# Second attention: scores as three single-pass products of split queries and keys

## Chip, cores and metric

One core of one Trainium2 chip runs the whole program in one launch. The metric is the device time of an execution in microseconds. Five engines matter: PE (TensorE, matrix products; its weight loads are listed as PEld), DVE (VectorE), ACT (ScalarE), POOL (GpSimd) and SP (SyncE, here only a queue of weight transfers). Each engine works through its own list of instructions in order, and the lists meet at semaphores.

## What is computed

Two transformer blocks follow each other over 256 tokens of width 2048. The first has a SwiGLU feed-forward part, a state-space branch beside a dilated attention, an output product, and a second feed-forward part. The second block projects the tokens and 256 context tokens with a wide `w_in`, runs a matrix LSTM branch and an attention branch on the result, gates both and merges them through three more products. Only the scores of the second block's attention are changed:

```python
def attend_blocks(q, k_all, v_all):          # q (B,S,16,128), k/v (B,512,4,128)
    ...
        s = jnp.einsum('bqkgd,btkd->bkgqt', qblk, k_all).astype(jnp.float32) * scale
        p = jax.nn.softmax(s, axis=-1).astype(v_all.dtype)
        return jnp.einsum('bkgqt,btkd->bqkgd', p, v_all)
```

There are 16 query heads, four to a key head; 256 queries and 512 keys (context and tokens), head width 128. Everything is float32.

## The kernel before

**The stream.** All large products run as one stream of weight chunks, 512 KB each (256 input rows by 512 output columns). SP loads a chunk into one of four raw slots; ACT rounds it to a single-pass format (`round_chunk`, line 242, `w_hi`); DVE subtracts to get the residue (`rest_chunk`, line 249, `w_lo`); PE forms three products per tile in `block_product`: rounded by rounded (L301), residue of the weights (L302) and residue of the activations (L303), 12 matmuls of 128x512 per chunk. Loading needs the residue of four chunks earlier; rounding chunk c on ACT needs PE to have used chunk c-4. So ACT and DVE stand up to four chunks ahead of PE.

**Work between chunks.** `stream_pe` and `stream_split` call a function once per chunk. On PE this tick comes after the chunk's product; on ACT and DVE tick j comes before the rounding or the residue of chunk j+4, in the same instruction list. `spread` turns ticks into steps at an even rate: after `skip` ticks, step s runs when `state * steps // chunks` exceeds s. The attention of the second block has 39 steps (`ATT2_STEPS`) over the 64 chunks of the jobs `x_z` and `x_ga` with 24 ticks skipped (`A2_AT`); step s falls at tick s+25. The ticks before belong to the preparation of queries and keys (`xq_step_...`). The rate is fixed by the chunks; nothing reorders the lists at run time.

**The steps.** Step s computes one score tile: head s//2, half s%2 of the queries, against all 512 keys, into one of three banks of `pst` (L2857). DVE takes the row maximum of it in step s (L2900, L2902). In step s+1 ACT takes the exponential in place (L2876) and DVE transposes 32x32 blocks into `a2_blocks` (L2888). Per head 16 transfers carry the blocks into `a2_keys`, twelve issued by POOL (L2911), four by ACT in every odd step; a head's blocks are reused two heads later, so DVE waits for the transfers of head h-2 before it transposes head h. In step s+6 PE multiplies by the values, eight records of 128x128 into one bank (L2868, `a2_out`), and DVE fetches that bank into `ob` one step after that (L2894, L2896, `a2_fetched`); PE waits for the fetch of the previous output before it writes the next.

**What comes before.** Keys are stored transposed in `keys_t`. The queries are scaled, turned in 32x32 blocks by DVE, and carried into `qb_t` by POOL in four parts, q00, q01, q10 and q11 (`carry_pool`, line 868, 16 transfers each): the first digit is the group of eight heads, the second the half of the tokens. A part is issued when the part before has landed. PE waits for q01 at step 0 and for q11 at step 16. In the last block of the job `x_z` and at its end, ACT applies Silu to gates (`gated_act`, L2640) and DVE multiplies (L2655); ACT loads another table for Silu than for the exponential.

Of the kernel before, what the change touches and what calls it, by code (L numbers as in the profile page):

```python
# [42 lines left out]
F32 = mybir.dt.float32  # L43
F32R = mybir.dt.float32r
ALU = mybir.AluOpType
ACT = mybir.ActivationFunctionType
X_AXIS = mybir.AxisListType.X

P = 128
SEQ = 256  # L50
D = 2048
KT = D // P
# [17 lines left out]
NH_B, NKV_B, HD_B = 16, 4, 128  # L70
# [45 lines left out]
def build(nc, A, out):  # L116
    ctx = ExitStack()
    with ctx:
        def sem(name):
            return ctx.enter_context(nc.semaphore(name))  # L120
# [3 lines left out]
        def at(name, shape, dt=F32, offset=None):  # L124
            size = 4 * int(np.prod(shape[1:]))
            if offset is None:
                offset = top[0]
                top[0] += -(-size // 32) * 32
            assert offset + size <= 229344, (name, offset, size)
            return nc.alloc_sbuf_tensor_at(name, shape, dt, offset=offset)  # L130
# [26 lines left out]
        stage0_dscale = top[0]  # L157
# [12 lines left out]
        stage0 = top[0]  # L170


        r = Region(stage0)
# [12 lines left out]
        pst = ctx.enter_context(nc.psum_tensor("pst", [P, 4, BLK], F32))  # L186
# [7 lines left out]
        tt_turned, tt_hi, tt_lo, pst_evac = sem("tt_turned"), sem("tt_hi"), sem("tt_lo"), sem("pst_evac")  # L194
# [12 lines left out]
        blocks_turned, blocks_moved = sem("blocks_turned"), sem("blocks_moved")  # L207
# [330 lines left out]
        ROW_PAIRS = KT // 2  # L538
# [321 lines left out]
        MOVED_UP_TO = {part: (i + 1) * MOVED for i, (part, _) in enumerate(CARRIED)}  # L860
# [257 lines left out]
        def job(name):  # L1118
            nch, nb = next((n, b) for j, n, b in JOBS if j == name)
            return AT[name] + (nch, nb)  # L1120
# [82 lines left out]
        def spread(step, eng, steps, *names, skip=0, parts=1, early=None, tail=0):  # L1203

            chunks = sum(job(name)[2] * job(name)[3] for name in names) * parts - skip - tail
            state = [-skip, 0]

            def between():
                if early is not None:
                    early(eng, state[0] + skip)  # L1210
                state[0] += 1
                while state[1] < min(state[0] * steps // chunks, steps):
                    step(eng, state[1])
                    state[1] += 1
            return between


        r = Region(stage0)
# [23 lines left out]
        r = Region(r.o)  # L1242
        par_ = r("ssm_par", [P, 22, ST])
        mod_ring_top = 224128
# [9 lines left out]
        r = Region(mix_x)  # L1254
# [713 lines left out]
        top2 = stage0 + 4 * (2 * FT * SEQ + 4 * BLK)  # L1968
        r = Region(top2)
# [2 lines left out]
        conv_w, conv_b = r("conv_w_sb", [P, KT, 3]), r("conv_b_sb", [P, KT])  # L1972
        gate_sel, b_if_col = r("gate_sel", [P, 4 * NH_A]), r("b_if_col", [P, 1])
        mh_col = r("mh_col", [P, KT])
        q_gain, k_gain = r("q_gain", [P, HD_B]), r("k_gain", [P, HD_B])
        rope = r("rope_sb", [P, 2, 2, 2, 32])
        rows_top = r.o
# [13 lines left out]
        r = Region(stage0)  # L1991
        keys_t, vals = r("keys_t", [P, NKV_B, 2 * SEQ]), r("vals", [P, 4, NKV_B * HD_B])
        area1 = r.o
        q_c, k_c = r("q_c", [P, NH_A, SEQ]), r("k_c", [P, NH_A, SEQ])
        area2 = r.o
# [7 lines left out]
        r = Region(area1)  # L2003
# [5 lines left out]
        r = Region(area5)  # L2009
# [6 lines left out]
        r = Region(area5)  # L2016
# [10 lines left out]
        qb_t, sg_b = at("qb_t", [P, NH_B, SEQ], offset=area2), at("sg_b", [P, 2, D], offset=area2)  # L2027
        ob = at("ob", [P, 2, D], offset=area4)
        r = Region(area5 + 4 * 2 * NKV_B * HD_B)
# [6 lines left out]

        a2_blocks = at("a2_blocks", [P, 2, 4, 2, 4, 32], offset=area5)
        a2_keys = [at(f"a2_keys{n}", [P, 2 * 4, P], offset=o) for n, o in enumerate((-(-r.o // 64) * 64, top2, mod_ring_top))]
        assert -(-r.o // 64) * 64 + 4096 <= top2

        ha_t, ob_t = at("ha_t", [P, KT, SEQ], offset=area3), at("ob_t", [P, KT, SEQ], offset=area4)
# [26 lines left out]
        def carry_rows_pool(pool, part, dst, src):  # L2068
# [5 lines left out]
        r = Region(area4)  # L2074
        ln_w_row, ln_b_row = r("ln_w_row", [P, D]), r("ln_b_row", [P, D])
        r = Region(area5)
# [14 lines left out]
        hn_sq, hn_ms, hn_root, hn_turnable, hn_turned, hn_stored = (  # L2091
            sem("hn_" + n) for n in ("sq", "ms", "root", "turnable", "turned", "stored"))
        gate_ready = sem("gate_ready")
        q_scaled, q_gained = sem("q_scaled"), sem("q_gained")
        a2_scores, a2_max, a2_probs, a2_turned, a2_out, a2_fetched = (
            sem("a2_" + n) for n in ("scores", "max", "probs", "turned", "out", "fetched"))
# [4 lines left out]
        M_, A_, S_ = ALU.mult, ALU.add, ALU.subtract  # L2101
# [573 lines left out]
        QH = NH_B // 2  # L2675
# [94 lines left out]
        TURN_BANKS = (0, 2, 4)  # L2770
# [62 lines left out]
        NQ = 2 * NH_B  # L2833
        SCALE_B = HD_B ** -0.5
        A2_LAG = 6
        A2_AT = 24
        ATT2_STEPS = NQ + A2_LAG + 1
# [3 lines left out]
        def attention2_spread(step, eng, keys):  # L2841

            def early(eng, n):
                if n < 32:
                    keys()
            return spread(step, eng, ATT2_STEPS, "x_z", "x_ga", skip=A2_AT, early=early)

        def attention2_step_pe(pe, s):
            if s == 0:
                pe.wait_ge(hn_stored, TURN_BANKS[2])  # L2850
            if s in (0, 2 * QH):
                pe.wait_ge(blocks_moved, MOVED_UP_TO["q%d1" % (s // (2 * QH))])
            if s < NQ:
                if s >= 3:
                    pe.wait_ge(a2_turned, s - 2)
                head, h = s // 2, s % 2
                pe.matmul(pst[:, s % 3, :], qb_t[:, head, h * P:(h + 1) * P], keys_t[:, head // 4, :],  # L2857
                          start=True, stop=True).then_inc(a2_scores, 1)
            u = s - A2_LAG
            if 0 <= u < NQ:  # L2860
                head, h = u // 2, u % 2
                for queue in range(2):
                    pe.wait_ge(a2_moved[queue][head % 2], A2_MOVED[queue] * (head // 2 + 1))
                if u >= 1:
                    pe.wait_ge(a2_fetched, u)
                kv = head // 4
                for b in range(4):
                    mm = pe.matmul(pst[:, 3, 0:HD_B], a2_keys[head % 3][:, 4 * h + b, :],  # L2868
                                   vals[:, b, kv * HD_B:(kv + 1) * HD_B], start=b == 0, stop=b == 3)
                mm.then_inc(a2_out, 1)  # L2870

        def attention2_step_act(act, s):
            u = s - 1
            if 0 <= u < NQ:
                act.wait_ge(a2_max, u + 1)
                act.activation(pst[:, u % 3, :], pst[:, u % 3, :], ACT.Exp, scale=SCALE_B,  # L2876
                               bias=row2[:, 0, u:u + 1], accum_out=row2[:, 1, u:u + 1]).then_inc(a2_probs, 1)
            if s >= 3 and s % 2 == 1 and s // 2 - 1 < NH_B:
                attention2_move(act, s // 2 - 1, 0)

        def attention2_step_dve(dve, s):
            u = s - 1
            if 0 <= u < NQ:
                head, h = u // 2, u % 2
                dve.wait_ge(a2_probs, u + 1)
                for queue in range(2) if head >= 2 else ():
                    dve.wait_ge(a2_moved[queue][head % 2], A2_MOVED[queue] * (head // 2))
                dve.transpose(a2_blocks[:, head % 2, :, h, :, :].rearrange("p d b c -> p b d c"),  # L2888
                              pst[:, u % 3, :].rearrange("p (b d c) -> p b d c", b=4, d=4)).then_inc(a2_turned, 1)
            u = s - A2_LAG - 1  # L2890
            if 0 <= u < NQ:
                head, h = u // 2, u % 2
                dve.wait_ge(a2_out, u + 1)
                steps.did(dve.reciprocal(row2[:, 2, u:u + 1], row2[:, 1, u:u + 1]))  # L2894
                steps.settle()
                dve.tensor_scalar(ob[:, h, head * HD_B:(head + 1) * HD_B], pst[:, 3, 0:HD_B],  # L2896
                                  row2[:, 2, u:u + 1], None, M_).then_inc(a2_fetched, 1)
            if s < NQ:
                dve.wait_ge(a2_scores, s + 1)
                steps.did(dve.tensor_reduce(row2[:, 2, s:s + 1], pst[:, s % 3, :], X_AXIS, ALU.max))  # L2900
                steps.settle()
                dve.tensor_scalar(row2[:, 0, s:s + 1], row2[:, 2, s:s + 1], -SCALE_B, None, M_).then_inc(a2_max, 1)  # L2902

        def attention2_move(eng, head, queue):

            eng.wait_ge(a2_turned, 2 * head + 2)
            if head >= 3:
                eng.wait_ge(a2_out, 2 * head - 4)
            for g in A2_GROUPS[queue]:
                for d in range(4):  # L2910
                    eng.dma_start(a2_keys[head % 3][32 * d:32 * d + 32, :, 32 * g:32 * g + 32],  # L2911
                                  a2_blocks[32 * g:32 * g + 32, head % 2, d, :, :, :].rearrange("p h b c -> p (h b) c")
                                  ).then_inc(a2_moved[queue][head % 2], 16)
# [449 lines left out]
```

## Time and profile before

| | |
|---|---|
| median of 3 runs | 3134.54 us (3131.03 to 3136.06) |
| profiled execution, its own time | 3132.38 us |
| its span, first to last instruction | 3130.6 us |
| mean granted TensorE clock | 0.998 |
| PE busy | 3106.1 us, 99% |
| DVE busy | 2141.5 us, 68% |
| ACT busy | 1464.7 us, 47% |
| POOL busy | 696.0 us, 22% |
| first score starts (in the span) | 2512.98 us |
| last output of the stage starts | 2674.14 us |

Busy shares are means over the whole span; the stage of the change is the stretch from about 2500 to 2680 us. Matmuls are pipelined, so the duration in a row is longer than the time until the next may start; differences of starts give the cost. Brackets at the end of a timeline row give the idle time before it and what ended it; `xN` merges N like instructions that follow each other.

### The profile page before, as it was taken

The numbers are of one execution on the slowest core, as the hardware profiler recorded it, in microseconds if no ns is written. First come the engines' busy times: TensorE is split into PE (matmuls) and PEld (weight loads), VectorE is DVE, ScalarE is ACT, GpSimd is POOL, SyncE is SP. The second block draws the span as 40 slices with busy tenths as digits, with TensorE's granted clock in tenths as the row PEclk, the third lists the DMA queues.
The fourth block names the chain that finished last, engine by engine and source line by source line (L and its number), as shares of the span: only waits on it lengthen the run. The fifth ranks groups of instructions, "written<-read, shape, count | busy, mean of one in ns | idle before, by whom it ended". The sixth has DMA issues, their size and how long they took to land.

```text
span 3130.6 us, 41593 instructions
## 1 busy us (share of the span) xinstructions
PE 3106.1 (99%) x14828; PEld 2561.6 (82%) x14828; DVE 2141.5 (68%) x2588; ACT 1464.7 (47%) x1805; POOL 696.0 (22%) x1079
## 2 busy tenths in 40 slices
PE   9999999999999999999999999999999999999998
PEld 8888888888777888888888888888888877888886
DVE  6888875556887568888786664655666866555556
ACT  5444444445337444444443545545455554445443
POOL 1111107947660001111012001000000577110000
PEclk9999999999999999999999999999999999999999
DMA  8999986555443679999888557546866677777754
GB/s 259 293 312 305 294 273 215 195 190 197 148 142 107 201 241 295 299 299 313 261 285 274 194 185 211 181 136 178 173 153 188 209 189 176 207 209 211 226 185 150
DMA packets 440029, 685.53 MB, mean 219 GB/s; under 512 B 137352, under 2 KB 145808, under 8 KB 439232
## 3 DMA queue, kind: packets, MB, share of 16 engines
q1 hardware_dynamic: 384176, 567.21, 56.3%
q0 software_dynamic: 38288, 114.15, 14.6%
q10 hardware_dynamic: 17408, 2.10, 0.5%
q8 instruction: 96, 1.57, 0.2%
q14 instruction: 61, 0.50, 0.0%
HBM read 647.93 MB, written 2.10 MB: 208 GB/s over the span
## 4 chain that ended last, share of the span: by engine, by line
PE 95%; DVE 2%; ACT 1%; POOL 1%; DMA 0%; issue 0%; SPq 0%; ACTq 0%; DVEq 0%; POOLq 0%
PE acc L301 24%; PE acc L303 24%; PE acc L302 24%; PE acc L1057 3%; PE pst L1057 2%; PE pst L1059 2%; PE acc L1059 2%; PE pst L1058 2%; PE acc L1058 2%; PE pst L2868 1%; PE pst L2547 1%; PE pst L2857 1%; DVE w_lo L249 1%; POOL a_keys L2911 0%; PE pst L1687 0%; PE pst L2380 0%
## 5 line engine op out<-in xcount | busy, mean ns | idle before, releaser
L249 DVE TENSOR_TENSOR w_lo<-w_raw,w_hi 128x1024 fp32r<-128x1024 f32 x1059 | 1312.0, 1246 | 813.7 <-ACT w_hi L242 806.0
L242 ACT ACTIVATE w_hi<-w_raw 128x1024 fp32r<-128x1024 f32 x1059 | 1120.4, 1060 | 1453.1 <-PE acc L303 1115.9
L301 PE MATMUL acc<-w_hi,act_hi 128*128 128x512 f32 (+1 forms) x3360 | 1318.8, 393 | 2.4 <-DVE act_lo L401 1.5
L303 PE MATMUL acc<-w_hi,act_lo 128*128 128x512 f32 (+1 forms) x3360 | 1302.1, 388 | 0.0
L302 PE MATMUL acc<-w_lo,act_hi 128*128 128x512 f32 (+1 forms) x3360 | 1301.5, 387 | 0.0
L301 PEld LDWEIGHTS acc<-w_hi,act_hi 128*128 128x128 f32 x3360 | 631.4, 188 | 133.1 <-issue 5.9
L303 PEld LDWEIGHTS acc<-w_hi,act_lo 128*128 128x128 f32 x3360 | 631.1, 188 | 127.8
L302 PEld LDWEIGHTS acc<-w_lo,act_hi 128*128 128x128 f32 x3360 | 631.6, 188 | 124.6 <-issue 1.4
L733 POOL DMA_DIRECT2D mod_ring<-in_w_mod x160 | 113.8, 711 | 972.0 <-DVE pst L753 772.0
L753 DVE SCALAR_TENSOR_TENSOR pst<-mod_ring,c_act,pst 128x512 f32<-128x512 f32 x285 | 214.5, 753 | 5.4
L1057 PE MATMUL acc<-w_hi,g_hi 128*128 128x512 f32 x344 | 134.3, 390 | 0.2 <-DVE g_lo L877 0.2
L1057 PE MATMUL pst<-w_hi,g_hi 128*128 128x512 f32 x344 | 134.3, 390 | 0.0
L1059 PE MATMUL pst<-w_hi,g_lo 128*128 128x512 f32 x344 | 133.9, 389 | 0.0
L1059 PE MATMUL acc<-w_hi,g_lo 128*128 128x512 f32 x344 | 133.9, 389 | 0.0
L1058 PE MATMUL acc<-w_lo,g_hi 128*128 128x512 f32 x344 | 133.8, 389 | 0.0
L1058 PE MATMUL pst<-w_lo,g_hi 128*128 128x512 f32 x344 | 133.8, 389 | 0.0
L2911 POOL DMA_DIRECT2D a_keys<-a_blocks x192 | 110.3, 583 | 34.6 <-DVE a_blocks L2888 25.5
L2520 POOL DMA_DIRECT2D m_bc<-m_rows x16 | 8.6, 541 | 404.7 <-DVE g_col L2316 284.1
L1057 PEld LDWEIGHTS acc<-w_hi,g_hi 128*128 128x128 f32 x344 | 64.6, 188 | 14.1 <-DVE g_lo L877 0.6
L1059 PEld LDWEIGHTS acc<-w_hi,g_lo 128*128 128x128 f32 x344 | 64.6, 188 | 13.5
L1059 PEld LDWEIGHTS pst<-w_hi,g_lo 128*128 128x128 f32 x344 | 64.6, 188 | 13.4
L1058 PEld LDWEIGHTS pst<-w_lo,g_hi 128*128 128x128 f32 x344 | 64.6, 188 | 13.3
(473 smaller groups left out, 2511.9 us busy)
## 6 DMA issues: line engine op xcount, KB each, us to landing
w_raw<-in_w_in SPq DMA_DIRECT2D x400, 512.0 KB, 4.0
w_raw<-in_ffn_w_down SPq DMA_DIRECT2D x168, 512.0 KB, 4.3
w_raw<-in_ffn_w_gate SPq DMA_DIRECT2D x160, 512.0 KB, 4.9
w_raw<-in_ffn_w_up SPq DMA_DIRECT2D x160, 512.0 KB, 6.3
mod_ring<-in_w_mod POOLq DMA_DIRECT2D x160, 512.0 KB, 5.8
w_raw<-in_w_out SPq DMA_DIRECT2D x64, 512.0 KB, 4.2
w_raw<-in_w_branch_a SPq DMA_DIRECT2D x32, 512.0 KB, 3.8
w_raw<-in_w_branch_b SPq DMA_DIRECT2D x32, 512.0 KB, 4.5
```

Source lines behind the costliest of these rows:

```text
L242: act.activation(weight_tiles(s)[0], w_raw[:, s % SLOTS, :], ACT.Copy).then_inc(w_hi_done, 1)
L249: dve.tensor_tensor(lo, w_raw[:, s % SLOTS, :], hi.bitcast(F32), ALU.subtract).then_inc(w_lo_done, 1)
L301: pe.matmul(o, xh, wh, start=k == 0, stop=False)
L302: pe.matmul(o, xh, wl, start=False, stop=False)
L303: mm = pe.matmul(o, xl, wh, start=False, stop=k == 2 * nch - 1)
L733: pool.dma_start(mod_ring[int(n >= 8 * MOD_PASSES["ffn2"])][n % 2][:].rearrange("p (k n) -> p k n", k=2), cols(A["w_mod_2"], 2 * (n % 8), ...
L753: ins = dve.scalar_tensor_tensor(out=part, in0=w, scalar=c, in1=part, op0=ALU.mult, op1=ALU.add)
L1057: pe.matmul(o, gh, wh, start=k == 0, stop=False)
L1058: pe.matmul(o, gh, wl, start=False, stop=False)
L1059: mm = pe.matmul(o, gl, wh, start=False, stop=k == FT - 1)
L2547: pe.matmul(o, decay[:, n % 2, st, th * P:(th + 1) * P], va[:, st, head, :], start=j == 0, stop=False)
L2911: eng.dma_start(a2_keys[head % 3][32 * d:32 * d + 32, :, 32 * g:32 * g + 32], a2_blocks[32 * g:32 * g + 32, head % 2, d, :, :, :].rearrang ...
```

## The change

Queries and keys are each split, as the weights of the stream are, into a rounded part and a residue, and a score becomes three single-pass products into the same bank instead of one float32 product. ACT rounds (`a2_hi_act`), DVE subtracts (`a2_lo_dve`). A step -1 is put in ahead of step 0: the spread starts one tick earlier and has one step more. Step -1 splits key head 0 and query head 0; after that query head n is split in step 2n-2 (even steps 0 to 28) and key head n in step 8n-4 (steps 4, 12, 20), each at the end of its step on ACT and on DVE. ACT, in step -1, waits for the stored keys and for all four parts of the queries. PE waits for the residue of the head's queries before each score, and its own two waits for the query parts are gone. The residues are written over `qb_t` and `keys_t`; the rounded parts have two buffers each.

```diff
--- before.py
+++ after.py
@@ -1972,6 +1972,7 @@
         conv_w, conv_b = r("conv_w_sb", [P, KT, 3]), r("conv_b_sb", [P, KT])
         gate_sel, b_if_col = r("gate_sel", [P, 4 * NH_A]), r("b_if_col", [P, 1])
         mh_col = r("mh_col", [P, KT])
+        gains_top = r.o
         q_gain, k_gain = r("q_gain", [P, HD_B]), r("k_gain", [P, HD_B])
         rope = r("rope_sb", [P, 2, 2, 2, 32])
         rows_top = r.o
@@ -2036,6 +2037,11 @@
 
         a2_blocks = at("a2_blocks", [P, 2, 4, 2, 4, 32], offset=area5)
         a2_keys = [at(f"a2_keys{n}", [P, 2 * 4, P], offset=o) for n, o in enumerate((-(-r.o // 64) * 64, top2, mod_ring_top))]
+        q_hi = at("q_hi", [P, 2, SEQ], F32R, offset=stage0_dscale)
+        q_lo = at("q_lo", [P, NH_B, SEQ], F32R, offset=area2)
+        k_hi = [at(f"k_hi{n}", [P, 2 * SEQ], F32R, offset=o) for n, o in enumerate((top2 + 4096, gains_top))]
+        k_lo = at("k_lo", [P, NKV_B, 2 * SEQ], F32R, offset=stage0)
+        assert gains_top + 4 * 2 * SEQ <= mod_ring_top and top2 + 4096 + 4 * 2 * SEQ <= gains_top - 4 * KT
         assert -(-r.o // 64) * 64 + 4096 <= top2
 
         ha_t, ob_t = at("ha_t", [P, KT, SEQ], offset=area3), at("ob_t", [P, KT, SEQ], offset=area4)
@@ -2843,19 +2849,54 @@
             def early(eng, n):
                 if n < 32:
                     keys()
-            return spread(step, eng, ATT2_STEPS, "x_z", "x_ga", skip=A2_AT, early=early)
+            return spread(lambda eng, s: step(eng, s - 1), eng, ATT2_STEPS + 1, "x_z", "x_ga", skip=A2_AT - 1, early=early)
+
+        def a2_split_at(s):
+
+            if (s + 4) % 8 == 0 and 1 <= (s + 4) // 8 < NKV_B:
+                yield "k", (s + 4) // 8
+            if s == -1:
+                yield "k", 0
+                yield "q", 0
+            elif s % 2 == 0 and s // 2 + 1 < NH_B:
+                yield "q", s // 2 + 1
+
+        def a2_split_of(head):
+            return head + 2 + min((head + 1) // 4, NKV_B - 1)
+
+        SPLIT_BEFORE = 3 * ROW_PAIRS
+        A2_SPLIT = [part for s in range(-1, ATT2_STEPS) for part in a2_split_at(s)]
+
+        def a2_hi_act(act, s):
+            for kind, n in a2_split_at(s):
+                if (kind, n) == ("k", 0):
+                    act.wait_ge(hn_stored, TURN_BANKS[2])
+                    act.wait_ge(blocks_moved, MOVED_UP_TO["q11"])
+                if n >= 2:
+                    act.wait_ge(a2_scores, 8 * n - 8 if kind == "k" else 2 * n - 2)
+                dst, src = (k_hi[n % 2][:], keys_t[:, n, :]) if kind == "k" else (q_hi[:, n % 2, :], qb_t[:, n, :])
+                act.activation(dst, src, ACT.Copy).then_inc(tt_hi, 1)
+
+        def a2_lo_dve(dve, s):
+            for kind, n in a2_split_at(s):
+                dve.wait_ge(tt_hi, SPLIT_BEFORE + A2_SPLIT.index((kind, n)) + 1)
+                dst, src, hi = ((k_lo[:, n, :], keys_t[:, n, :], k_hi[n % 2][:]) if kind == "k" else
+                                (q_lo[:, n, :], qb_t[:, n, :], q_hi[:, n % 2, :]))
+                dve.tensor_tensor(dst, src, hi.bitcast(F32), S_).then_inc(tt_lo, 1)
 
         def attention2_step_pe(pe, s):
-            if s == 0:
-                pe.wait_ge(hn_stored, TURN_BANKS[2])
-            if s in (0, 2 * QH):
-                pe.wait_ge(blocks_moved, MOVED_UP_TO["q%d1" % (s // (2 * QH))])
-            if s < NQ:
+            if 0 <= s < NQ:
+                if s == 0:
+                    pe.wait_ge(hn_stored, TURN_BANKS[2])
                 if s >= 3:
                     pe.wait_ge(a2_turned, s - 2)
                 head, h = s // 2, s % 2
-                pe.matmul(pst[:, s % 3, :], qb_t[:, head, h * P:(h + 1) * P], keys_t[:, head // 4, :],
-                          start=True, stop=True).then_inc(a2_scores, 1)
+                pe.wait_ge(tt_lo, SPLIT_BEFORE + a2_split_of(head))
+                qh, ql = q_hi[:, head % 2, h * P:(h + 1) * P], q_lo[:, head, h * P:(h + 1) * P]
+                kh, kl = k_hi[head // 4 % 2][:], k_lo[:, head // 4, :]
+                pe.matmul(pst[:, s % 3, :], qh, kh, start=True, stop=False)
+                pe.matmul(pst[:, s % 3, :], qh, kl, start=False, stop=False)
+                pe.matmul(pst[:, s % 3, :], ql, kh, start=False, stop=True).then_inc(a2_scores, 1)
             u = s - A2_LAG
             if 0 <= u < NQ:
                 head, h = u // 2, u % 2
@@ -2877,6 +2918,7 @@
                                bias=row2[:, 0, u:u + 1], accum_out=row2[:, 1, u:u + 1]).then_inc(a2_probs, 1)
             if s >= 3 and s % 2 == 1 and s // 2 - 1 < NH_B:
                 attention2_move(act, s // 2 - 1, 0)
+            a2_hi_act(act, s)
 
         def attention2_step_dve(dve, s):
             u = s - 1
@@ -2895,11 +2937,12 @@
                 steps.settle()
                 dve.tensor_scalar(ob[:, h, head * HD_B:(head + 1) * HD_B], pst[:, 3, 0:HD_B],
                                   row2[:, 2, u:u + 1], None, M_).then_inc(a2_fetched, 1)
-            if s < NQ:
+            if 0 <= s < NQ:
                 dve.wait_ge(a2_scores, s + 1)
                 steps.did(dve.tensor_reduce(row2[:, 2, s:s + 1], pst[:, s % 3, :], X_AXIS, ALU.max))
                 steps.settle()
                 dve.tensor_scalar(row2[:, 0, s:s + 1], row2[:, 2, s:s + 1], -SCALE_B, None, M_).then_inc(a2_max, 1)
+            a2_lo_dve(dve, s)
 
         def attention2_move(eng, head, queue):
```

## Rows read from the trace of the kernel before

**Rows 1.** The page's busy times: us (share of the span) and instructions of each engine.
```profile
PE 3106.1 (99%) x14828; PEld 2561.6 (82%) x14828; DVE 2141.5 (68%) x2588; ACT 1464.7 (47%) x1805; POOL 696.0 (22%) x1079
```

**Rows 2.** Waits from 2500 to 2680: us in total, times, longest.
```profile
ACT w_hi L242 <- PE acc L303: 70.6, 34, 4.1
```

**Rows 3.** Timeline of PE, one later step: start us, us, line, tiles.
```profile
2559.70 0.39 PE L301 MATMUL acc<-w_hi,act_hi 128*128 128x512 f32 x1
...
2561.06 1.02 PE L2857 MATMUL pst<-keys_t,qb_t 128*128 128x512 f32 x2
2561.92 1.05 PE L2868 MATMUL pst<-vals,a_keys 128*128 128x128 f32 x8
2562.73 0.48 PE L301 MATMUL acc<-w_hi,act_hi 128*128 128x512 f32 x1
...
2565.56 1.02 PE L2857 MATMUL pst<-keys_t,qb_t 128*128 128x512 f32 x2
```

**Rows 4.** Timeline of PE, steps 0 and 1.
```profile
2512.98 1.02 PE L2857 MATMUL pst<-keys_t,qb_t 128*128 128x512 f32 x2
...
2516.60 1.02 PE L2857 MATMUL pst<-keys_t,qb_t 128*128 128x512 f32 x2
```

**Rows 5.** Timeline of POOL from 2485 to 2540.
```profile
2502.85 6.90 POOL L868 DMA_DIRECT2D qb_t<-qb_nat  x12 [4.21 <-DMA qb_t<-qb_nat]
2514.78 2.30 POOL L868 DMA_DIRECT2D qb_t<-qb_nat  x4 [5.03 <-issue]
2522.80 13.78 POOL L2911 DMA_DIRECT2D a_keys<-a_blocks  x24 [5.71 <-DVE a_blocks L2888]
```

**Rows 6.** DMA issues, 2515.0 to 2515.5, then 2517.0 to 2517.5; last: us to landing.
```profile
qb_t<-qb_nat POOLq DMA_DIRECT2D x2, 32.0 KB, 1.9
...
qb_t<-qb_nat POOLq DMA_DIRECT2D x1, 32.0 KB, 3.5
```

**Rows 7.** Timeline of ACT: roundings of chunks 27 and 29.
```profile
2507.80 1.06 ACT L242 ACTIVATE w_hi<-w_raw 128x1024 fp32r<-128x1024 f32 x1 [1.66 <-PE acc L303]
...
2513.24 1.06 ACT L242 ACTIVATE w_hi<-w_raw 128x1024 fp32r<-128x1024 f32 x1 [1.66 <-PE acc L303]
```

**Rows 8.** Groups by line and form: busy us, mean ns of one.
```profile
L404 DVE TENSOR_TENSOR ob_lo<-ob_t,ob_hi 128x256 fp32r<-128x256 f32 x16 | 6.7, 418 | 0.0
...
L386 ACT ACTIVATE ob_hi<-ob_t 128x256 fp32r<-128x256 f32 x16 | 6.4, 400 | 0.0
...
L2194 DVE TENSOR_TENSOR act_lo<-ux_t,act_hi 128x512 fp32r<-128x512 f32 x8 | 5.4, 683 | 0.0
...
L2189 ACT ACTIVATE act_hi<-ux_t 128x512 fp32r<-128x512 f32 x8 | 4.9, 615 | 0.0
```

**Rows 9.** Timeline of all engines from 2533 to 2542.3.
```profile
2533.29 0.72 DVE L2888 STREAM_TRANSPOSE a_blocks<-pst 128x512 f32<-128x512 f32 x1 [2.31 <-DMA a_keys<-a_blocks]
...
2536.54 1.28 ACT L2640 ACT_TABLE_LOAD   x1
...
2540.16 0.66 ACT L2876 ACTIVATE pst<-pst,row 128x512 f32<-128x512 f32 x1
...
2541.76 0.35 DVE L2896 TENSOR_SCALAR ob<-pst,row 128x128 f32<-128x128 f32 x1
...
2542.26 0.35 PE L2868 MATMUL pst<-vals,a_keys 128*128 128x128 f32 x1 [2.00 <-DMA a_keys<-a_blocks]
```

**Rows 10.** Windows of 1 us: busy us of each engine, then PEclk, DMA, GB/s.
```profile
2543.00:2544.00 1.00, 1.00 (x6) 0.90 (x5) 1.00 (x2) 0.71 (x2) 0.71 (x2) 0.53 0.43 75
...
2546.00:2547.00 1.00, 1.00 (x5) 0.82 (x4) 0.00 (x0) 0.00 (x0) 1.00 (x3) 0.77 0.86 330
```

**Rows 11.** The same at the end of the span.
```profile
3123.00:3124.00 1.00, 0.00 (x0) 0.00 (x0) 0.96 (x3) 0.00 (x0) 0.00 (x0) 0.66 0.00 0
```

**Rows 12.** Timeline of DVE, one later step.
```profile
2557.62 0.69 DVE L2900 TENSOR_REDUCE row<-pst 128x1 f32<-128x512 f32 x1 [1.43 <-PE pst L2857]
...
2560.34 0.35 DVE L2896 TENSOR_SCALAR ob<-pst,row 128x128 f32<-128x128 f32 x1
```

## The prediction

> **What bounds the kernel now.** I read the page's busy times first: TensorE (PE) works through 99% of the span [rows 1]. So a microsecond of PE work saved or lost moves the end by one, unless an older wait of PE swallows it. Next came PE's timeline in the changed stretch, for the price of a score and of its surroundings. From step 6 on, a step is one chunk of the big product (12 matmuls), one score (two float32 records) and one output product of eight small matmuls. The reader is to see starts, since the durations overlap: six chunk matmuls between 2559.70 and 2561.06 make 0.227 us each, a score holds PE from 2561.06 to 2561.92, 0.86 us, the outputs 0.81 us, and the next score comes 4.50 us after the last [rows 3]. Before step 6 there is no output, and steps are 3.62 us apart [rows 4]. Then the queues the edit touches: POOL, which carries the turned queries into `qb_t`, ACT and VectorE (DVE).
>
> **The products.** Each of 32 scores loses 0.86 us and gains three single-pass matmuls of the shape the chunk has, 128x512 with a 128x128 stationary tile: 3 x 0.227 = 0.68 us. That is 0.18 us less, 32 x 0.18 = 5.7 us in all. The added weight load is hidden as the chunk's own are: their cadence already holds one load per matmul. Bounds: nothing saved if the products in this place do not reach the chunk's cadence, 5.7 if they do; I take the full 0.18, the nearest row being the same form of matmul.
>
> **The splits.** 20 roundings on ACT and 20 subtractions on DVE. Prices from equal shapes elsewhere: ACT 0.62 us for 512 columns and 0.40 for 256, DVE 0.68 and 0.42 [rows 8]; so ACT 4 x 0.62 + 16 x 0.40 = 8.9 us, DVE 4 x 0.68 + 16 x 0.42 = 9.4 us over the stage. After the first pair they run two steps before PE needs them, and ACT's own new waits, for a free rounded buffer, ask for scores that the exponential just before them has already needed. ACT waited 70.6 us for PE in 34 waits before rounding chunks, and that covers its part [rows 2]. DVE idles 1.43 us per step before its maximum [rows 12]; without that, its part would land in a loop PE does wait for. That loop: score, maximum (starts 2557.62), exponential, transpose, then the fetch of the previous output, which starts at 2560.34, takes 0.35 and frees the bank for the next output [rows 12], which starts at 2561.92 [rows 3]. Slack 1.92 - 0.69 = 1.2 us. It shrinks by 0.18 (shorter step) and, on even steps, by 0.42; on three steps a key split adds 0.68. So 0.6 us is left on even steps and about -0.1 on the three: bounds 0 and 5 us over the stage, and I take 0.3.
>
> **The moved step, which I hold decisive.** Step -1 is put after chunk 24, one chunk ahead of step 0; the count of ticks leaves steps 0 to 38 where they were. On ACT it begins with a wait that PE used to have only at step 16: `blocks_moved` up to q11, the last 16 block moves of the queries. Behind it stand in ACT's order the roundings of chunks 28 and on; DVE waits for ACT, and PE's step 0 for both. When is it met? POOL issues q11's first 12 moves at 2502.85, sits 5.03 us, and issues the last four from 2514.78 to 2517.08 [rows 5]. A move of that kind took 1.9 us when issued at 2515 and 3.5 when issued at 2517, beside a weight load [rows 6]. I take 2519.3 for the last arrival, L: nearer the 1.9, because the weight loads stop when ACT stops (the raw slots are full); bounds 2518.9 and 2520.6. ACT reaches the wait at 2508.86, after the rounding of chunk 27 [rows 7]; PE reaches step 0 at 2512.98 [rows 4]. Chunks 25 to 27 are ready, but the score stands ahead of 26 in PE's order.
>
> From L: keys rounded 0.62, keys' residue 0.68 (the queries' rounding runs beside it), queries' residue 0.42, with some 0.1 of hand-overs: L + 1.8 = 2521.1. PE stands from 2512.98 to 2521.1, 8.1 us.
>
> **What then becomes of the old wait.** PE already stood 2.00 us at step 7, until 2542.26. The row blames a transfer, but output 0 and output 1 read the same keys, and PE had used them one step before; what ends at 2542.11 is DVE's fetch of output 0 (2541.76 + 0.35). DVE had waited for exponential 6, and ACT ran that at 2540.16, behind a Silu fetch whose table load starts at 2536.54; earlier, at 2533.29, DVE had waited 2.31 us for the key moves [rows 9], which POOL began at 2522.80 [rows 5]. This chain hangs on ACT and POOL, not on PE's pace: 29.0 us from the rounding of chunk 29 at 2513.24 [rows 7] to 2542.26. After the change ACT starts that rounding at L + 0.62 + 0.40 + 1.06 + 0.40 = L + 2.5 (chunk 28 and a second query split lie between): 2521.8, 8.5 us later; and at step 6 another query split, 0.40, stands ahead of Silu. So step 7's output starts at about 2542.3 + 8.9 = 2551.2. PE without this wait is there after six steps of 3.62 - 0.18, one of 4.50 - 0.18 and a score: 2521.1 + 20.6 + 4.3 + 0.7 = 2546.7. So the gain of steps 0 to 7 (8 x 0.18) is swallowed, and only 24 scores pay: 24 x 0.18 = 4.3 us.
>
> **The clock.** After the 2.00 us wait PE ran at 0.53 of full speed at 2543 and was at 0.77 on its way back at 2546, four slices of 1 us that lost 0.47 + 0.50 + 0.50 + 0.23 = 1.7 us [rows 10]; these are its levels of 1.2 and 2.4 GHz. At the end, after PE's last work, the clock falls at 3123 [rows 11]. An 8 us stand will, I think, end at the low level and cost 1.7 us again; these fall before step 7, where PE would still wait 2551.2 - 2546.7 - 1.7 = 2.8 us, so they cost nothing. The fall after step 7 I keep, as before. The Trainium skill speaks against this change here: "TensorE: Matmul & The Clock Gate", Part 1 (the HAM clock gate), says that an idle array drops to half its clock and that only sustained activity gives it back. By it both stands are paid, which is the third rival below.
>
> **Sum.** +8.9 (step 7 later) - 4.3 (24 scores) + 0.3 (key steps) = +4.9 us. The profiled execution's own time is 3132.38, which gives 3137.3; the three runs have their median 2.2 us higher. Over these four executions the mean is 3133.5, so I predict 3138 for a median. About 0.2%, 6.3 us, is what a measurement of this kernel can tell from no change. With L's bounds, the clock after step 7 gone (-1.7) and up to 2 us of spread between runs, the forecast itself reaches from 3134 to 3142.
>
> **Rivals.**
> 1. *The wait is hidden* and the products pay: 3133.5 - 5.7 + 0.3 = 3128. It needs the last blocks by 2512.98 - 1.8 = 2511.2; POOL issues four of them after that, unless its 5.03 us stand goes. Chance 0.08.
> 2. *The old wait is lost in the new one*: the other engines catch up while PE stands, and step 7 finds its output bank free. Then +8.1 + 1.7 (clock) - 2.0 - 1.7 - 5.7 + 0.3 = +0.7: 3134. For it: DVE and ACT are idle for some 10 us. Against: what they need starts only with score 0. Chance 0.14.
> 3. *The clock is paid twice*: +4.9 + 1.7 = +6.6: 3140. For it the row at 2543; against it the wait at step 7, which covers the first loss. Chance 0.14.
> 4. *DVE becomes the bound, slower*: from step 8 the loop of maximum, split, chunk residue, transpose and fetch is longer than PE's step of 4.50 - 0.18 = 4.32 us. It decides from 0.6 us of further delay per even step; at 0.5 us beyond that for 12 even steps it costs 6.0: +10.9, 3144. For it the slack of 0.6; against it, it is still slack. Chance 0.11.
> 5. *The products do not get cheaper*, 0.86 as before: +4.9 + 4.3 = +9.2: 3143. Against it all chunk rows. Chance 0.05.
>
> **How the numbers follow.** The forecast keeps 0.48. Of it 0.36 lie within 6.3 us of before and 0.12 above. Rival 1 gives 0.05 faster and 0.03 same, rival 2 0.01 faster and 0.13 same, rival 3 0.06 same and 0.08 slower, 4 and 5 0.16 slower. Faster 0.06, same 0.58, slower 0.36. The range 3132 to 3145 leaves out rival 1 and the far tails of 4.
>
> **What would show it.** Right: a PE gap of 7 to 10 us before the first score, released by DVE's query residue, with ACT idle from about 2509 to the last `qb_t` move; scores 0.68 us long and steps 4.32 us apart from step 8; a gap of 2 to 4 us before step 7's output; granted clock near 0.5 right after the first gap. Wrong: no gap at step 0 (rival 1); no gap at step 7 (2); PE waits for DVE on most steps (4); steps still 4.50 apart without waits (5).

## The result, and the profile after

The changed kernel takes 3140.09 us (median of 19 runs, 3135.84 to 3142.68), the kernel before 3134.78 us beside it (median of 19, one of which took 10316.86 us, for a reason that the record does not give). The ratio is 1.0018, 95% interval 1.0011 to 1.0024: 5.6 us slower (3.4 to 7.5). That is small, but clear of no change. The forecast was 3138 us, 4.9 us slower. The profiled execution took 3138.26 us, 5.88 more than that of before. 1.13 us of this arose ahead of the changed stage, in identical code (first scores are due at 2514.12 here, 0.23 us after the last chunk matmul starts, at 2512.98 in [rows 4], and up to 2517 in other runs). So 4.75 us belong to the stage, and the places of two runs are compared below by their distance from where step 0 is due.

The page's busy times, and the PE waits of the changed kernel in the stage (us in total, times, longest):

```profile
PE 3104.7 (99%) x14860; PEld 2571.4 (82%) x14860; DVE 2149.0 (69%) x2608; ACT 1471.4 (47%) x1825; POOL 695.3 (22%) x1079
...
PE pst L2897 <- DVE q_lo L2885: 6.8, 1, 6.8
PE pst L2909 <- DVE ob L2938: 3.6, 1, 3.6
```

Two waits are left in the stage: a new one before the first score, and the old one at step 7, grown from 2.00 us [rows 9] to 3.58. PE's timeline shows both, and one later step:

```profile
2513.89 0.39 PE L303 MATMUL acc<-w_hi,act_lo 128*128 128x512 f32 x1
2521.12 0.77 PE L2897 MATMUL pst<-k_hi,q_hi 128*128 128x512 f32 x1 [6.85 <-DVE q_lo L2885]
...
2552.10 2.01 PE L2909 MATMUL pst<-vals,a_keys 128*128 128x128 f32 x8 [3.58 <-DVE ob L2938]
...
2557.41 0.40 PE L2897 MATMUL pst<-k_hi,q_hi 128*128 128x512 f32 x1
2557.65 0.40 PE L2898 MATMUL pst<-k_lo,q_hi 128*128 128x512 f32 x1
2557.88 0.39 PE L2899 MATMUL pst<-k_hi,q_lo 128*128 128x512 f32 x1
2558.11 1.05 PE L2909 MATMUL pst<-vals,a_keys 128*128 128x128 f32 x8
...
2562.47 1.05 PE L2909 MATMUL pst<-vals,a_keys 128*128 128x128 f32 x8
```

A score now holds PE for 2558.11 - 2557.41 = 0.70 us (0.86 in [rows 3]), and outputs follow each other by 4.36 us (4.50). What the first gap waits for is in ACT's and POOL's timelines; the first fence is ACT, the second POOL:

```profile
2508.93 1.06 ACT L242 ACTIVATE w_hi<-w_raw 128x1024 fp32r<-128x1024 f32 x1 [1.66 <-PE acc L303]
2519.29 0.63 ACT L2878 ACTIVATE k_hi<-keys_t 128x512 fp32r<-128x512 f32 x1 [9.29 <-DMA qb_t<-qb_nat]
2519.82 0.40 ACT L2878 ACTIVATE q_hi<-qb_t 128x256 fp32r<-128x256 f32 x1
...
2521.38 1.04 ACT L242 ACTIVATE w_hi<-w_raw 128x1024 fp32r<-128x1024 f32 x1
...
2529.11 0.66 ACT L2917 ACTIVATE pst<-pst,row 128x512 f32<-128x512 f32 x1
```

```profile
2515.63 2.30 POOL L868 DMA_DIRECT2D qb_t<-qb_nat  x4 [4.87 <-issue]
2531.75 13.78 POOL L2954 DMA_DIRECT2D a_keys<-a_blocks  x24 [13.82 <-DVE a_blocks L2930]
```

ACT idles 9.29 us with the roundings of the weight chunks queued behind the wait; the last four `qb_t` moves leave POOL from 2515.63 on; in [rows 5] the same four left from 2514.78 on. The last of the four, and the us from its issue to its landing:

```profile
qb_t<-qb_nat POOLq DMA_DIRECT2D x1, 32.0 KB, 1.9
```

The clock, in slices of 1 us as in [rows 10], at the first gap and behind the second:

```profile
2518.00:2519.00 1.00, 0.00 (x0) 0.00 (x0) 0.00 (x0) 0.00 (x0) 0.00 (x0) 0.50 0.24 49
2521.00:2522.00 1.00, 0.88 (x2) 0.81 (x3) 0.80 (x1) 1.00 (x3) 0.00 (x0) 0.50 0.00 0
2524.00:2525.00 1.00, 1.00 (x5) 0.76 (x4) 1.00 (x1) 0.98 (x3) 0.00 (x0) 0.58 0.77 240
...
2552.00:2553.00 1.00, 0.90 (x4) 0.94 (x5) 0.97 (x3) 0.23 (x1) 1.00 (x3) 0.57 1.05 253
...
2555.00:2556.00 1.00, 1.00 (x4) 0.78 (x4) 0.00 (x0) 0.00 (x0) 1.00 (x3) 0.72 0.86 115
```

PE resumes at 1.2 GHz (0.50) and has 2.4 GHz again after 2524.8, some 3.7 us of work at half speed: step 1 starts 5.23 us after step 0, the steps behind it 3.40 us apart, so 1.8 us are lost. Behind the second gap two outputs lie 6.01 us apart instead of 4.36, 1.65 us lost; before the change it was 6.18 instead of 4.50, 1.68 us.

### The profile page after: what moved, and what is told of

It is laid out like the page before. It is cut to its first block, busy times and chain, and to the rows that moved or that the text cites. A ratio compares the mean times of both kernels' runs of the same rounds, so it can differ in the third digit from the quotient of the medians.

```text
span 3136.5 us, 41726 instructions
## 1 busy us (share of the span) xinstructions
PE 3104.7 (99%) x14860; PEld 2571.4 (82%) x14860; DVE 2149.0 (69%) x2608; ACT 1471.4 (47%) x1825; POOL 695.3 (22%) x1079
## 4 chain that ended last, share of the span: by engine, by line
PE 95%; DVE 2%; POOL 1%; DMA 1%; issue 1%; ACT 1%; SPq 0%; ACTq 0%; DVEq 0%; POOLq 0%
PE acc L301 24%; PE acc L303 24%; PE acc L302 24%; PE acc L1057 3%; PE pst L1057 2%; PE pst L1059 2%; PE acc L1058 2%; PE acc L1059 2%; PE pst L1058 2%; PE pst L2909 1%; PE pst L2553 1%; DVE w_lo L249 1%; POOL qb_t L868 1%; PE pst L1687 0%; PE pst L2386 0%
```

## Experiments

Theory: the loss hangs on when ACT gets past the wait for q11, through a chain by way of exponentials, Silu, key moves and DVE's fetch to step 7's output; the gain is what the scores after step 7 save. Rivals: PE's stand at step 0 counts as such; the splits cost; the products do not pay.

**Two waits instead of one.** Step -1 asks only for what it reads:

```diff
                 if (kind, n) == ("k", 0):
                     act.wait_ge(hn_stored, TURN_BANKS[2])
-                    act.wait_ge(blocks_moved, MOVED_UP_TO["q11"])
+                    act.wait_ge(blocks_moved, MOVED_UP_TO["q01"])
+                if (kind, n) == ("k", 1):
+                    act.wait_ge(blocks_moved, MOVED_UP_TO["q11"])
```

> The changed kernel, but step -1 waits only for query part q01 (heads 0 to 7 need no more), and the wait for q11 moves to step 4, ahead of the second key split. My theory (the loss hangs on when ACT gets past the wait for q11, the gain on the scores after step 7): the 7.0 us gap before the first score goes to under 0.3 us; the gap before step 7's output, 2.0 us before the change, grows to about 4, because the scores come faster and ACT has two more query roundings in that chain (0.8 us); from step 8 the steps stay 4.36 us apart. Time: +0.8 - 24 x 0.15 = -2.8 us against the kernel before, ratio 0.9991. Rival (the splits' own work on ACT and DVE is what costs): the first gap goes, but the time stays at +2 us or more, with new PE waits for DVE in the steps. Rival (the products do not pay): the time equals before within 0.5 us.

Measured: ratio 0.9993 (0.9984 to 1.0002), median 3131.99 us against 3135.21. The only PE wait left in the stage is at step 7, and the key split follows ACT's rounding of chunk 27 with no idle time (PE's row, then ACT's):

```profile
2544.21 1.69 PE L2911 MATMUL pst<-vals,a_keys 128*128 128x128 f32 x8 [4.06 <-DVE ob L2940]
```

```profile
2510.36 0.61 ACT L2880 ACTIVATE k_hi<-keys_t 128x512 fp32r<-128x512 f32 x1
```

The first gap is gone with two lines of waits, all splits and products kept. Against the change's 1.0018 (upper end here 1.0002, lower end there 1.0011) that is a clear difference: the wait for q11 is the loss, and the splits' own work is not. Whether this kernel beats the one before is not clear from its interval alone; it does not exclude that the products do not pay either, which the next two runs and their rows decide.

**The products alone**, on the kernel before:

```diff
-                pe.matmul(pst[:, s % 3, :], qb_t[:, head, h * P:(h + 1) * P], keys_t[:, head // 4, :],
-                          start=True, stop=True).then_inc(a2_scores, 1)
+                qh, kh = act_hi[:, head, h * P:(h + 1) * P], act_hi[:, 2:4, :].rearrange("p k t -> p (k t)")
+                pe.matmul(pst[:, s % 3, :], qh, kh, start=True, stop=False)
+                pe.matmul(pst[:, s % 3, :], qh, kh, start=False, stop=False)
+                pe.matmul(pst[:, s % 3, :], qh, kh, start=False, stop=True).then_inc(a2_scores, 1)
```

> The kernel before with three single-pass products per score in place of one float32 product and nothing else: no splits, no step -1, no moved wait. The operands are the stream's own rounded activations, so the scores are other numbers of the same shape. My theory: the gap before step 7's output hangs on ACT and POOL and swallows the gain of the scores ahead of it, so it grows from 2.0 to about 3.2 us and only 24 scores pay: 24 x 0.15 = -3.6 us, ratio 0.9988. Rival (every score pays): -5 us, ratio 0.9984, with the gap unchanged at 2.0 us. Rival (the products do not get cheaper here): 0.

Measured: 0.9989 (0.9980 to 0.9998), -3.4 us, and the gap at step 7 grew, by more than expected:

```profile
2546.22 1.33 PE L2870 MATMUL pst<-vals,a_keys 128*128 128x128 f32 x8 [4.09 <-DVE ob L2898]
```

The faster scores ahead of step 7 ended in the wait (4.09 instead of 2.00 us). Of these 2.09 us PE came 1.72 earlier, counted from step 0: ahead of step 6 its steps are 3.40 us apart instead of 3.63, so that a score saves 0.23 us there, not the expected 0.15. The other 0.37 us are a later fetch, whose cause stays open. The interval alone would also hold "every score pays" (0.9984); the gap speaks against it.

**Float scores with the splits**, the changed kernel less its products:

```diff
-                pe.matmul(pst[:, s % 3, :], qh, kh, start=True, stop=False)
-                pe.matmul(pst[:, s % 3, :], qh, kl, start=False, stop=False)
-                pe.matmul(pst[:, s % 3, :], ql, kh, start=False, stop=True).then_inc(a2_scores, 1)
+                pe.matmul(pst[:, s % 3, :], qh.bitcast(F32), kh.bitcast(F32), start=True, stop=True).then_inc(a2_scores, 1)
```

> The changed kernel with all its splits, its step -1 and its waits, but each score is again one float32 product (of the rounded parts only; the residues are formed and waited for, not multiplied). My theory: the first gap stays 7 us, step 7's output starts where it starts in the changed kernel (its chain does not know of PE's pace), the gap before it is 8 x 0.15 = 1.2 us shorter than the changed kernel's 3.6, and then steps are 4.50 us apart: +8.7 us against before, ratio 1.0028. Rival (PE's pace decides step 7): the gap stays 3.6 us and the time is +10 us. Rival (the loss of the change is in the products): about 0.

Measured: 1.0029 (1.0018 to 1.0040). PE's two gaps:

```profile
2521.28 2.04 PE L2897 MATMUL pst<-k_hi,q_hi 128*128 128x512 f32 x2 [7.00 <-DVE q_lo L2885]
...
2552.20 1.13 PE L2907 MATMUL pst<-vals,a_keys 128*128 128x128 f32 x8 [1.79 <-DVE ob L2936]
```

Step 0 was due at 2521.28 - 7.00 = 2514.28, so step 7's output comes 37.92 us after it; 37.98 in the changed kernel, 29.28 before. PE's scores were slower and its output came at the same place: the chain sets it. The gap is 1.8 us shorter than the changed kernel's and not 1.2, since a score costs PE 0.23 us more ahead of step 6. The two ratios, 1.0029 (all but the products) and 0.9989 (the products), multiply to the 1.0018; each has an interval of about 0.001 to either side.

**The wait alone**, on the kernel before:

```diff
             def early(eng, n):
                 if n < 32:
                     keys()
+                if n == A2_AT and eng is nc_act:
+                    eng.wait_ge(blocks_moved, MOVED_UP_TO["q11"])
```

> The kernel before with one thing added: ACT waits for query part q11 at the tick of the changed kernel's step -1. No splits, no new products; PE's own waits are the old ones, so nothing holds its first score. My theory: ACT comes late to the exponentials, the Silu and the key moves by the time from its rounding at 2513.24 to the arrival of q11 plus one rounding, 5.9 us; PE runs its first six steps undisturbed and then stands at steps 6 and 7 for 2.0 + 5.9 us in all: +5.9 us, ratio 1.0019. Rival (the loss was PE's wait for the split itself): no gap at step 0, so 0 us.

Measured: 1.0016 (1.0007 to 1.0025). PE's first score was not held; its rows:

```profile
2517.25 1.02 PE L2859 MATMUL pst<-keys_t,qb_t 128*128 128x512 f32 x2
...
2541.84 1.13 PE L2870 MATMUL pst<-vals,a_keys 128*128 128x128 f32 x8 [1.81 <-DMA a_keys<-a_blocks]
...
2550.82 1.13 PE L2870 MATMUL pst<-vals,a_keys 128*128 128x128 f32 x8 [4.22 <-DVE ob L2898]
```

and ACT's and POOL's:

```profile
2512.07 1.06 ACT L242 ACTIVATE w_hi<-w_raw 128x1024 fp32r<-128x1024 f32 x1 [1.66 <-PE acc L303]
2520.95 2.01 ACT L242 ACTIVATE w_hi<-w_raw 128x1024 fp32r<-128x1024 f32 x2 [7.82 <-DMA qb_t<-qb_nat]
```

```profile
2517.36 2.30 POOL L868 DMA_DIRECT2D qb_t<-qb_nat  x4 [3.87 <-issue]
```

One wait on an engine 53% idle costs 5 us (2 to 8) although PE's own list is unchanged: "no gap at step 0, so 0 us" falls. In the trace step 7's output comes 33.57 us after step 0, 4.3 later than before and not 5.9, because in this run q11 arrived 8.88 us after the rounding of chunk 27 began (10.36 in the changed kernel): POOL's last four moves left 1.41 us sooner after that rounding, 1.0 us of it by a shorter stand (3.87 instead of 4.87). An arrival after 8.88 us puts the rounding of chunk 29 4.5 us behind its place before, close to the 4.3 by which the output is late.

**The fetch first.** In the changed kernel, DVE's step with the fetch of the old output ahead of the transpose. Eight lines are moved and none is changed (`...` stands for lines left out):

```diff
         def attention2_step_dve(dve, s):
+            u = s - A2_LAG - 1
+            if 0 <= u < NQ:
+                head, h = u // 2, u % 2
+                dve.wait_ge(a2_out, u + 1)
+                ...
             u = s - 1
             if 0 <= u < NQ:
...
-            u = s - A2_LAG - 1
-            if 0 <= u < NQ:
-                head, h = u // 2, u % 2
-                dve.wait_ge(a2_out, u + 1)
-                ...
             if 0 <= s < NQ:
```

> The changed kernel with one order swapped on DVE: in each step the fetch of the old output comes ahead of the transpose that waits for the exponential. My theory (step 7's output waits for DVE's fetch of output 0, which stood behind exponential 6 and the Silu): the fetch follows the gate product on DVE directly, the gap before step 7's output falls from 3.6 to about 2.5 us, and the time from +5.3 to about +4.3 us against before; the first gap stays 7 us. Rival (the profile's row of before, which names the key transfers): the gap and the time do not change.

Measured: 1.0012 (1.0003 to 1.0021), not to be told from the change by its time. The trace tells: DVE's fetch, then PE's output.

```profile
2551.93 1.66 DVE L2661 SCALAR_TENSOR_TENSOR ha<-ha,stat,acc 128x256 f32<-128x256 f32 x4 [0.50 <-ACT acc L2646]
2553.51 0.16 DVE L2928 RECIPROCAL row<-row 128x1 f32<-128x1 f32 x1
2553.70 0.35 DVE L2930 TENSOR_SCALAR ob<-pst,row 128x128 f32<-128x128 f32 x1
```

```profile
2554.20 1.47 PE L2909 MATMUL pst<-vals,a_keys 128*128 128x128 f32 x8 [2.59 <-DMA a_keys<-a_blocks]
```

The gap fell from 3.58 to 2.59 us, and the output starts 0.15 us after the fetch ends, as in [rows 9]. PE's row names the key transfers here, as it did before, but in the code output 1 waits for the same transfers as output 0, which had already run, and only the fetch was moved: the name is wrong, the fetch is the releaser.

**Versions that beat both.** First the two waits with the fetch first.

> Both edits: q01 and q11 waited for where they are needed, and the fetch ahead of the transpose. My theory: no first gap, step 7's gap about 3 us (4.1 with the two waits alone, less 1.1); time -3.3 us against before with two waits measured at -2.2 (ratio 0.9993) less 1.1, ratio 0.9990. Rival (the swapped order delays the transposes and so the key moves): not better than the two waits alone, ratio 0.9993 or above.

Measured: 0.9986 (0.9977 to 0.9995), median 3129.66 us; one PE wait is left in the stage, at step 7:

```profile
2543.18 2.05 PE L2911 MATMUL pst<-vals,a_keys 128*128 128x128 f32 x8 [3.24 <-DMA a_keys<-a_blocks]
```

The interval also holds the rival's 0.9993; the gap, 3.24 instead of 4.06 us, speaks for the theory (about 3). Then also the last Silu gate of `x_z` two chunks later: its waiting fetch is handed to the next job's list (in part, cuts marked).

```diff
...
-            fetch_waiting()
+            if not hand_on:
+                fetch_waiting()
+            return waiting
...
-            stream_split(act, "x_z", gated_act(act, ACT.Silu, 4), between, late=2)
-            stream_split(act, "x_ga", store(...), between, late=2)
+            left = stream_split(act, "x_z", gated_act(act, ACT.Silu, 4), between, late=2, hand_on=True)
+            stream_split(act, "x_ga", store(...), between, late=2, waiting=left)
```

DVE's two calls are edited likewise; its call for `x_ga` gains `late=2` as well.

> As the kernel with two waits and the fetch first, and the last Silu gate of the job x_z (with its product on DVE) is done two chunks later, inside the next job, where steps are long and the fetch no longer waits for an exponential. My theory: no gap of PE over 0.5 us at step 0 and at step 7, granted clock 1.00 through the stage, all 32 scores pay: -5.0 (32 x 0.155) - 2.0 (old gap) - 1.7 (clock) = -8.7 us against before, ratio 0.9972. Rival (key transfers set step 7's time, whatever ACT does): a gap of 2 us or more stays near step 7, ratio 0.9990 as without the late Silu. Rival (the gap only moves to steps 9 and 10, where the Silu now stands): total waits of PE in the stage stay over 2 us.

Measured: 0.9978 (0.9969 to 0.9987), median 3128.18 us against 3134.33: the fastest kernel here. My 0.9972 lies inside the interval, but "no gap over 0.5 us" failed:

```profile
2545.05 1.13 PE L2914 MATMUL pst<-vals,a_keys 128*128 128x128 f32 x8 [1.36 <-DVE ob L2935]
```

In all PE waited 2.1 us for this fetch in two places, 1.36 us at step 7 and 0.71 at step 10. No 10 us slice of the stage shows a granted clock under 1.00. The rival on key transfers asked for a gap of 2 us or more at step 7, which is not there; but DVE had waited 1.89 us for key transfers two steps earlier, and what is left of the gap probably comes from there, though no run tests it. The other rival, a gap that moves to the late Silu, holds in part: its bound on the total of the waits, 2 us, is just passed.

**The same two orders on the kernel before**, with float scores:

> The kernel before, float32 scores and all, with the fetch ahead of the transpose and the last Silu gate two chunks later. My theory: the 2.0 us gap at step 7 goes, and with it the low clock after it, 1.7 us: -3.7 us, ratio 0.9988. Then the change itself, rightly placed, is worth 8.7 - 3.7 = 5.0 us. Rival (the clock's loss is not tied to that gap): -2.0 us, ratio 0.9994. Rival (key transfers set the gap): 0.

Measured: 0.9989 (0.9980 to 0.9998); one PE wait of 0.4 us in the stage, clock at full. So the old gap with its clock cost some 3.4 us (0.6 to 6.3), near the expected 3.7. The interval also holds the rival's 2.0; the clock that stays up with the gap gone speaks against it. The change on top of it is worth 0.9978 / 0.9989, about 3.4 us, not the 5.0 I had worked out: the means of the eleven runs of either kernel lie 3.2 us apart, with a 95% interval of some 1.5 to either side.

## Why the prediction held, step by step

- **Products.** 0.68 us forecast, 0.70 measured; steps 4.36 apart, not 4.32, so that a score saves 0.15 us where it pays and not 0.18. The form was right: the first of the three starts at the chunk's own cadence. Ahead of step 6 a score saves 0.23 us, which [rows 3], a later step, do not show (3.62 us of [rows 4] less 12 x 0.227 would have); it is swallowed all the same.
- **Splits.** The trace has 623 and 407 ns on ACT, 683 and 416 ns on DVE, the prices of [rows 8] within 2%. PE shows no wait for them outside the two gaps, so my 0.3 us for the key steps was not there.
- **Arrival of q11.** Forecast 2519.3 with 2518.9 as its lower bound; on the clock of before it was 2519.29 - 1.13 = 2518.2. This is the term that was mis-sized. I had put the landing times of [rows 6], 1.9 and 3.5 us, behind the end of POOL's last issue (2517.08). They count from its start, 0.58 us earlier: here the last issue runs from 2517.35 to 2517.93 and lands after 1.9 us; ACT starts at 2519.29, 1.94 us after the start and only 1.36 after the end. From 2516.50 the bounds would have been 2518.4 and 2520.0. The rest is a margin of 0.3 us that I had put on the 1.9, and POOL, which was 0.28 us earlier. That the shorter landing time would hold was right. A bound from one trace was too tight in any case: with the same list of POOL, its stand before the last four moves lies between 3.87 and 5.07 us over the ten profiles. PE's first gap was accordingly 7 us, not 8.1.
- **Step 7.** Its output forecast 8.9 us late, 8.71 measured (2552.10 - 1.13 - 2542.26), by errors that cancel. ACT began the rounding of chunk 29 1.5 us earlier than forecast (7.0 us late instead of 8.5), and the chain from there took 30.7 us instead of my 29.4. So the sum came this close partly by luck.
- **The clock.** I had the first loss cost nothing because of the wait at step 7. On PE that held: its 1.8 us went into the wait. But the step failed in part, because it looked at PE alone: at half speed PE's second score ended late, and DVE's list shows what came of it.

ACT's and DVE's rows of before at exponential 1, then DVE's timeline of the changed kernel:

```profile
2520.98 0.66 ACT L2876 ACTIVATE pst<-pst,row 128x512 f32<-128x512 f32 x1
...
2521.79 0.72 DVE L2888 STREAM_TRANSPOSE a_blocks<-pst 128x512 f32<-128x512 f32 x1 [0.20 <-ACT pst L2876]
```

```profile
2527.23 0.69 DVE L2942 TENSOR_REDUCE row<-pst 128x1 f32<-128x512 f32 x1 [1.48 <-PE pst L2899]
2527.96 0.15 DVE L2944 TENSOR_SCALAR row<-row 128x1 f32<-128x1 f32 x1
2528.04 1.66 DVE L2661 SCALAR_TENSOR_TENSOR ha<-ha,stat,acc 128x256 f32<-128x256 f32 x4
2529.61 1.22 DVE L249 TENSOR_TENSOR w_lo<-w_raw,w_hi 128x1024 fp32r<-128x1024 f32 x1
2530.74 0.71 DVE L2930 STREAM_TRANSPOSE a_blocks<-pst 128x512 f32<-128x512 f32 x1
...
2542.81 0.72 DVE L2930 STREAM_TRANSPOSE a_blocks<-pst 128x512 f32<-128x512 f32 x1 [1.95 <-DMA a_keys<-a_blocks]
```

The maximum of score 1 waits 1.48 us for PE; behind it stand the gate product and a chunk's residue, so the transpose comes 1.63 us after exponential 1 began (2529.11), where it took 0.81 before (2520.98 and 2521.79), and POOL's key moves start 0.8 us later for it. Against the 29.0 us of before the chain is 1.7 us longer: 0.8 by this, 0.6 between the start of the key moves and the transpose that waits for them (11.06 us to 2542.81, 10.49 before), whose cause stays open, and 0.3 of the split at step 6, for which I had 0.4. So a part of the low clock on PE was paid through DVE and POOL. This is worked out from the rows; no run has the first gap without the low clock. The Trainium skill's rule in "TensorE: Matmul & The Clock Gate", Part 1, that an idle array falls to half its clock and must work to get it back, is what the rows show at both gaps, with 0.50 while PE stands and until 2524.8 at the first, and 0.57 as it resumes at the second (1.00 in the slice before). That the second loss was paid as before the change, and the first only in part, follows from the order of the waits.

- **Sum.** 8.7 - 3.95 (step 7's output 9.84 us late by the trace's own clock, the stage's last PE row 2683.76 against 2677.87, 5.89) = 4.75 us; forecast 8.9 - 4.3 + 0.3 = 4.9. Of the 3.95 us the 24 scores gave 3.63, 0.15 each; the other 0.32 came in the last steps, which have no score. The last PE rows, of before and of the changed kernel:

```profile
2677.87 0.39 PE L2959 MATMUL pst<-ident_sb,mod_col 128*16 128x128 f32 x2
```

```profile
2683.76 0.39 PE L3002 MATMUL pst<-ident_sb,mod_col 128*16 128x128 f32 x2
```

- **Rivals.** "The wait is hidden" fell with the gap at step 0, "the old wait is lost in the new one" with the 3.58 us at step 7, "DVE becomes the bound" and "the products do not get cheaper" with the 4.36 us steps. "The clock is paid twice" (+6.6) lies inside the interval of the time, so it falls by the rows alone: PE still stood 3.58 us at step 7, so its own first loss, 1.8 us, was covered there, and only the 0.8 us by way of DVE came through.

## What to carry to other kernels

A wait moved to another engine's list must be priced there, with all that is queued behind it: here one semaphore on ACT, an engine 47% busy, cost more than 32 cheaper products gained. Make a moved wait ask only for the part that its step reads. Before counting a saving on the busiest engine, look for the next place where it already waits: here a saving ahead of that place was lost in the wait (2.00 us grew to 4.09), and a delay that fed the wait came through almost whole (4.3 of 4.5 us).

## What the runs showed that I had not expected

The time POOL stood before the last four block moves varied between kernels in which POOL's list is the same up to there (5.03, 4.87, 3.87 us), and with it the cost of waiting for them. The row that ends an idle time named a transfer in three kernels (before, with the fetch first, and with the two waits and the fetch first) where only the other semaphore had been late. And after a gap of 3.24 us the clock stayed at 0.50 for five whole slices, from 2543 to 2548, longer than after the 7 us gap (PE at half speed for 3.7 us):

```profile
2543.00:2544.00 1.00, 0.82 (x4) 0.85 (x5) 1.00 (x3) 0.85 (x1) 1.00 (x3) 0.50 1.01 360
...
2547.00:2548.00 1.00, 1.00 (x3) 0.72 (x3) 0.00 (x0) 0.00 (x0) 1.00 (x2) 0.50 0.66 176
```

(kernel with two waits and the fetch first, slices of 1 us). By the distance of the output behind a gap to the next one, less the usual step, gaps of 1.36 and 1.79 us cost under 0.1 us beyond themselves, six from 2.00 to 4.22 us cost 1.65 to 1.71, and this one 2.8. In the kernel before, PE also stood 2.08 us far ahead of the stage, until 1007.75, with the clock at 1.00 from 1006 to 1012. The length of the gap alone does not give the loss.
